# Gate and up of one feed-forward as seven block products a pair of tiles, its down projection in three rounds

## What was changed

In the second feed-forward the first pair of hidden tiles is done as before. For each of the other ten pairs (`STEPS`), the product of 256 hidden features by 1024 inputs by 512 tokens is cut in two along each dimension, and the four quarters of the result are formed from seven products of quarters (Strassen's scheme in Winograd's form) instead of eight. Each of the seven (`form`) covers gate and up, four blocks each with three products, so it has 24 matmuls of 256 columns, and a pair has 168. Sums and differences of the weight quarters are made by GpSimd in the landed weights (`s_forms`), those of x once, by GpSimd (`x_forms`, from tiles that ACT scales in `scale_x`). ACT copies partial results out of PSUM (`snapshot`), DVE adds to them (`add_to`) and scales. Split weights have three slots of 8 blocks instead of two of 11. Weights come by groups of 2 MB, one for each pair and two for each round of down, in two alternating buffers. Down runs in three rounds, over 8, 8 and 6 hidden tiles, after steps 3, 7 and 10, each adding to x; the hidden tiles then need 8 tiles of room (`turn_hi`, `turn_lo`). Loops of this feed-forward are unrolled. The diff, cut to its core:

```diff
+ROUNDS = (((0, 8), (1, 2, 3)), ((8, 8), (4, 5, 6, 7)), ((16, 6), (8, 9, 10)))
+STEPS = KF // 2 - 1
+FORMS = 7
+H = T // 2
+WP = KD * P
+CONV = (1,)
...
+MADE_AS = {3: 1, 4: 2, 2: 3, 5: 4}
...
+            W_AT[U_FFN[ffn] + j] = j % 3 * WP
+            W_FREE[U_FFN[ffn] + j] = U_FFN[ffn] + j - (2 if j > 1 else 1)
...
-        w_hi = sb("w_hi", [P, 2, KH2 * P], F32R)
-        w_lo = sb("w_lo", [P, 2, KH2 * P], F32R)
+        w_hi = sb("w_hi", [P, 3 * WP], F32R)
+        w_lo = sb("w_lo", [P, 3 * WP], F32R)
...
+        def form_source(s, m):
+            return {0: quarter(s, 0, 0), 1: quarter(s, 0, 1), 2: quarter(s, 0, 0), 3: as_form(s1), 4: quarter(s, 1, 0),
+                    5: quarter(s, 0, 1), 6: quarter(s, 1, 1)}[m]
...
+                if g == 0:
+                    sp.wait_ge(qk_done, 8 * NQ)
+                    sp.wait_ge(c_qk_done, NQ)
+                elif g == 1:
+                    sp.wait_ge(lo_ready, U_FFN[ffn] + 4)
+                else:
+                    sp.wait_ge(lo_ready, group_units(ffn, g - 2)[-1] + 1)
...
+            def form(ffn, s, m):
+                q, n = q_of(ffn, s), u_form(ffn, s, m)
+                bank = ps_s[:, (s + 1) % 2 + 2 * (m in (1, 3, 5)), :]
+                if m < 2 and s < 3:
+                    pe.wait_ge(up_scaled if m else gate_scaled, TILES_BEFORE[ffn] + s)
+                elif m == 0:
+                    pe.wait_ge(last_scaled, q - 1)
+                elif m == 1:
+                    pe.wait_ge(added, 3 * q - 3)
+                elif m == 2:
+                    pe.wait_ge(snapped, 3 * q + 1)
+                elif m == 3:
+                    pe.wait_ge(added, 3 * q + 1)
+                elif m == 4:
+                    pe.wait_ge(snapped, 3 * q + 2)
+                elif m == 5:
+                    pe.wait_ge(snapped, 3 * q + 3)
+                elif m == 6:
+                    pe.wait_ge(added, 3 * q + 2)
+                pe.wait_ge(lo_ready, n + 1)
+                for j in range(2):
+                    for k in range(4):
+                        if m in (0, 1, 5):
+                            at = (k + 4 * (m > 0)) * T + (0 if m == 5 else H)
+                            x_hi, x_lo = xg_hi[:, at:at + H], xg_lo[:, at:at + H]
+                        else:
+                            t = {3: 0, 2: 1, 4: 2, 6: 3}[m]
+                            x_hi, x_lo = quarters_of_x(xt_hi)[:, t, k, :], quarters_of_x(xt_lo)[:, t, k, :]
+                            if s == 1 and m == 2 and j == 0 and k % 2 == 0:
+                                pe.wait_ge(xt_lo_ready, 2 * CONV.index(ffn) + k // 2 + 1)
+                        at = (4 * j + k) * P
+                        last_mm = three(bank[:, j * H:(j + 1) * H], weight(w_hi, n, at, at + P), weight(w_lo, n, at, at + P),
+                                        x_hi, x_lo, m in (0, 1, 3) and j == 0 and k == 0, j == 1 and k == 3,
+                                        skip_group_check=True)
+                last_mm.then_inc(unit_done, 1)
+            def down_round(ffn, version_out, r):
+                c, many, last_step = CONV.index(ffn), ROUNDS[r][0][1], ROUNDS[r][1][-1]
+                def blocks(d, tiles):
+                    n = u_down(ffn, r, d)
+                    for k in tiles:
+                        last_mm = three(ps_y[:, d % 2, :], weight(w_hi, n, k * P, (k + 1) * P), weight(w_lo, n, k * P, (k + 1) * P),
+                                        tile_of(turn_hi, k), tile_of(turn_lo, k), k == 0, k == many - 1)
+                    return last_mm
+                if r == 0:
+                    pe.wait_ge(act_lo_ready, TILES_BEFORE[ffn] + 2)
+                pe.wait_ge(turn_lo_ready, q_of(ffn, last_step))
+                for d in range(2):
+                    if r:
+                        pe.wait_ge(part_added, 2 * KD * c + KD * r - KD + d + KD - 1)
+                    pe.wait_ge(lo_ready, u_down(ffn, r, d) + 1)
+                    blocks(d, range(many - 2))
+                pe.wait_ge(turn_lo_ready, q_of(ffn, last_step) + 1)
+                for d in range(2):
+                    blocks(d, range(many - 2, many)).then_inc(unit_done, 1)
+                for d in range(2, KD):
+                    if r < 2:
+                        pe.wait_ge(part_added, 2 * KD * c + KD * r + d - 1)
+                    else:
+                        pe.wait_ge(x_ready, KD * version_out + d - 1)
+                    pe.wait_ge(lo_ready, u_down(ffn, r, d) + 1)
+                    blocks(d, range(many)).then_inc(unit_done, 1)
...
+            def scale_x(ffn, c, gain):
+                x = x_t[:, :].rearrange("p (h k c) -> p h k c", h=2, k=4)
+                for h in range(2):
+                    for k in range(2):
+                        at = gain + 4 * h + 2 * c + k
+                        last = nc.scalar.activation(scaled_x(c)[:, h, k, :], x[:, h, 2 * c + k, :], ACT.Copy,
+                                                    scale=cols[:, at:at + 1])
+                last.then_inc(x_scaled, 1)
+            def x_forms_high(ffn, c):
+                act.wait_ge(t_made, 2 * CONV.index(ffn) + c + 1)
+                copy(quarters_of_x(xt_hi)[:, :, 2 * c:2 * c + 2, :], differences(c)).then_inc(xt_hi_ready, 1)
...
+            def snapshot(ffn, s, m, dst):
+                act.wait_ge(unit_done, u_form(ffn, s, m) + 1)
+                copy(dst, ps_s[:, (s + 1) % 2 + 2 * (m == 3), :].rearrange("p (m c) -> p m c", m=2)).then_inc(snapped, 1)
+            def step(ffn, s):
+                q, n = q_of(ffn, s), u_form(ffn, s, 0)
+                follows = s not in [steps_[0] for _, steps_ in ROUNDS]
+                split(n + 2)
+                if follows:
+                    pair_of_silu(q - 1)
+                if s == 1:
+                    act.wait_ge(xt_lo_ready, 2 * CONV.index(ffn) + 2)
+                else:
+                    act.wait_ge(pair_product, q)
+                snapshot(ffn, s, 0, pair_gu[:, :, 0, H:T])
+                split(n + 3)
+                if follows:
+                    pair_high(ffn, s - 1)
+                split(n + 4)
+                snapshot(ffn, s, 2, pair_gu[:, :, 0, 0:H])
+                split(n + 5)
+                snapshot(ffn, s, 3, pair_gu[:, :, 1, 0:H])
+                split(n + 6)
+                split(n + 7)
+                split(n + 8)
+            def down_round(ffn, version_out, gain, r):
+                s = ROUNDS[r][1][-1]
+                pair_of_silu(q_of(ffn, s))
+                for d in range(KD):
+                    split(u_down(ffn, r, d) + 2)
+                    if d == 0:
+                        pair_high(ffn, s)
+                    if r == 2:
+                        take_x(version_out, d, gain, d % 2)
             def square_tokens(h, q):
                 act.wait_ge(x_landed[NQ * h + q], 16)
                 at = NQ * h + q
...
+            def add_to(ffn, s, m, dst):
+                dve.wait_ge(unit_done, u_form(ffn, s, m) + 1)
+                dve.wait_ge(snapped, 3 * q_of(ffn, s) + {1: 1, 4: 3, 5: 2}[m])
+                tt(dst, in_halves(ps_s[:, (s + 1) % 2 + 2 * (m != 4), :]), dst, ALU.add).then_inc(added, 1)
+            def scale_last(ffn, s):
+                dve.wait_ge(unit_done, u_form(ffn, s, 6) + 1)
+                tt(pair_gu[:, :, 1, H:T], in_halves(ps_s[:, (s + 1) % 2, :]), rstd_of(H, 2), ALU.mult).then_inc(last_scaled, 1)
+            def product(q):
+                dve.wait_ge(pair_silu, q + 1)
+                dve.wait_ge(pair_scaled, 2 * q + 2)
+                dve.wait_ge(last_scaled, q + 1)
+                tt(work[:, :, :], pair_gu[:, 0, :, :], pair_gu[:, 1, :, :], ALU.mult).then_inc(pair_product, 1)
+            def pair_low(ffn, s):
+                q = q_of(ffn, s)
+                at = (2 * s - ROUNDS[round_of(s)][0][0]) * T
+                dve.wait_ge(turn_hi_ready, q + 1)
+                tt(turn_lo[:, at:at + 2 * T], work[:, :, :].rearrange("p a t -> p (a t)"), f32(turn_hi[:, at:at + 2 * T]),
+                   ALU.subtract).then_inc(turn_lo_ready, 1)
+            def step(ffn, s):
+                q, n = q_of(ffn, s), u_form(ffn, s, 0)
+                follows = s not in [steps_[0] for _, steps_ in ROUNDS]
+                if follows:
+                    scale_last(ffn, s - 1)
+                split(n + 2)
+                if follows:
+                    product(q - 1)
+                split(n + 3)
+                add_to(ffn, s, 1, pair_gu[:, :, 0, H:T])
+                split(n + 4)
+                if follows:
+                    pair_low(ffn, s - 1)
+                dve.wait_ge(added, 3 * q + 1)
+                c11 = pair_gu[:, :, 0, H:T]
+                tt(c11, c11, rstd_of(H, 2), ALU.mult).then_inc(pair_scaled, 1)
+                split(n + 5)
+                split(n + 6)
+                add_to(ffn, s, 4, pair_gu[:, :, 1, 0:H])
+                split(n + 7)
+                add_to(ffn, s, 5, pair_gu[:, :, 0, 0:H])
+                dve.wait_ge(added, 3 * q + 3)
```

(183 more changed lines are left out.)

159 lines of the change are left out of this document (132 added, 27 removed).

## The program it belongs to

```python
D_MODEL, SEQ, D_FF, DEPTH = 1024, 512, 2816, 2

def swiglu(h, wg, wu, wd):
    return (jax.nn.silu(h @ wg) * (h @ wu)) @ wd

def reference(x, ...):                       # x: (1, 512, 1024) float32
    for layer in range(DEPTH):
        h = rms_norm(x, ffn_norm[layer, 0])
        x = x + 0.5 * swiglu(h, ffn_w_gate[layer, 0], ffn_w_up[layer, 0], ffn_w_down[layer, 0])
        h = rms_norm(x, mix_norm[layer])
        x = x + (hybrid_mixer(h, ...) if layer % 2 == 0 else pool_mixer(h, ...))
        h = rms_norm(x, ffn_norm[layer, 1])
        x = x + 0.5 * swiglu(h, ffn_w_gate[layer, 1], ffn_w_up[layer, 1], ffn_w_down[layer, 1])
    return x
```

## The kernel as it stood

| quantity | before |
|---|---|
| time, median of three | 1744.32 us |
| span of the profiled execution | 1744.6 us |
| PE busy (share of the span) | 1731.3 us (99%) |
| PEld busy (weight loads) | 1415.9 us (81%) |
| DVE busy | 821.2 us (47%) |
| ACT busy | 576.3 us (33%) |
| POOL (GpSimd) busy | 120.0 us (7%) |
| chain that ended last, share of PE | 97% |
| DMA, mean over the span | 94 GB/s |

### Profiler output for the unedited kernel

How to read it: one execution, slowest core, us unless ns; L and a number is a source line. 1 busy time by engine, 2 the same in 40 slices (tenths; PEclk the granted TensorE clock), 3 DMA queues, 4 the chain that set the end, 5 groups by cost and what they waited for, 6 DMA issues and landing times.

```text
span 1744.6 us, 21647 instructions
## 1 busy us (share of the span) xinstructions
PE 1731.3 (99%) x8052; PEld 1415.9 (81%) x8052; DVE 821.2 (47%) x1014; ACT 576.3 (33%) x796; POOL 120.0 (7%) x115
## 2 busy tenths in 40 slices
PE   8999999999999999999999999999999999999999
PEld 6888888887876688888888888888888888888887
DVE  5544443337788554444433254444332654444323
ACT  5333333233337443333322233333222533333211
POOL 0500000112014210000001000000011000000000
PEclk9999999999999999999999999999999999999999
DMA  6333343353420033333333233333332233333331
GB/s 180 104 97 96 96 115 92 94 123 76 100 64 26 18 102 98 97 96 96 111 103 103 81 96 97 96 96 103 106 95 70 85 97 96 96 96 114 100 99 48
DMA packets 321904, 163.93 MB, mean 94 GB/s; under 512 B 15140, under 2 KB 320264, under 8 KB 321864
## 3 DMA queue, kind: packets, MB, share of 16 engines
q1 hardware_dynamic: 321288, 162.92, 32.6%
q10 hardware_dynamic: 576, 0.48, 0.1%
HBM read 160.89 MB, written 2.10 MB: 93 GB/s over the span
## 4 chain that ended last, share of the span: by engine, by line
PE 97%; DVE 1%; DMA 1%; ACT 0%; issue 0%; ACTq 0%; SPq 0%; POOL 0%; DVEq 0%
PE ps_s L546 21%; PE ps_s L547 21%; PE ps_s L548 21%; PE ps_y L546 9%; PE ps_y L547 9%; PE ps_y L548 9%; PE ps_s L855 1%; PE ps_y L884 1%; PE ps_aux L904 1%; DMA x_in<-in_x 0%; PE ps_stat L741 0%; PE ps_s L852 0%; DVE w_lo L1435 0%; PE ps_s L778 0%; DMA partner<-work 0%
## 5 line engine op out<-in xcount | busy, mean ns | idle before, releaser
L1435 DVE TENSOR_TENSOR w_lo<-raw,w_hi 128x1024 fp32r<-128x1024 f32 (+2 forms) x272 | 357.7, 1315 | 717.7 <-ACT w_hi L1073 717.4
L546 PE MATMUL ps_s<-xg_hi,w_hi 128*128 128x512 f32 x1568 | 614.6, 392 | 0.2 <-DVE w_lo L1435 0.2
L548 PE MATMUL ps_s<-xg_hi,w_lo 128*128 128x512 f32 x1568 | 610.9, 390 | 0.0
L547 PE MATMUL ps_s<-xg_lo,w_hi 128*128 128x512 f32 x1568 | 610.9, 390 | 0.0
L1073 ACT CAST w_hi<-raw 128x1024 fp32r<-128x1024 f32 (+2 forms) x274 | 306.9, 1120 | 568.5 <-PE ps_y L548 290.5
L546 PEld LDWEIGHTS ps_s<-xg_hi,w_hi 128*128 128x128 f32 x1568 | 294.6, 188 | 64.7 <-issue 1.7
L547 PEld LDWEIGHTS ps_s<-xg_lo,w_hi 128*128 128x128 f32 x1568 | 294.6, 188 | 61.7 <-issue 1.4
L548 PEld LDWEIGHTS ps_s<-xg_hi,w_lo 128*128 128x128 f32 x1568 | 294.5, 188 | 61.0
L546 PE MATMUL ps_y<-act_hi,w_hi 128*128 128x512 f32 x695 | 270.9, 390 | 0.0
L548 PE MATMUL ps_y<-act_hi,w_lo 128*128 128x512 f32 x695 | 270.7, 389 | 0.0
L547 PE MATMUL ps_y<-act_lo,w_hi 128*128 128x512 f32 x695 | 270.7, 389 | 0.0
(11 more groups left out here) (321 smaller groups left out, 942.3 us busy)
## 6 DMA issues: line engine op xcount, KB each, us to landing
raw<-in_ffn_w_gate SPq DMA_DIRECT2D x88, 512.0 KB, 3.9
raw<-in_ffn_w_up SPq DMA_DIRECT2D x88, 512.0 KB, 3.9
raw<-in_ffn_w_down SPq DMA_DIRECT2D x64, 704.0 KB, 4.5
raw<-in_hyb_w_in SPq DMA_DIRECT2D x18, 512.0 KB, 3.9
x_in<-in_x SPq DMA_DIRECT2D x8, 256.0 KB, 6.4
w_raw<-in_hyb_cmp_w SPq DMA_DIRECT2D x4, 512.0 KB, 6.3
raw<-in_hyb_w_in SPq DMA_DIRECT2D x8, 256.0 KB, 3.7
raw<-in_hyb_w_out SPq DMA_DIRECT2D x16, 128.0 KB, 2.9
```

Of the source, the lines that this page charges most:

```text
L546: mm(bank, hi, x_hi, start=first, stop=False, **kw)
L547: mm(bank, hi, x_lo, start=False, stop=False, **kw)
L548: return mm(bank, lo, x_hi, start=False, stop=last, **kw)
L1435: tt(w_lo[:, n % 2, 0:size], raw[:, n % 4, 0:size], f32(w_hi[:, n % 2, 0:size]), ALU.subtract).then_inc(lo_ready, 1)
```

## Measured

Run time went up by 1.1%.

The change made the kernel slower: 1764.39 us against 1744.44 us for the kernel before on the same chip, a ratio of 1.0111 with a 95% interval of 1.0096 to 1.0125, about 20 us. The span of the profiled execution is 1762.3 us.

The account below looks back on a forecast made before the run. PE was taken as the bound, 97% of the chain of waits: 1744.3 - 15.6 saved over ten pairs + 3 for start and ends of rounds = about 1732 us, in 8 of 10 cases between 1726 and 1750.

Parts of the forecast that it names:

- What bounds the kernel (TensorE): Where the change acts, PE is the bound: 97% of the chain of waits, with the other engines idle around it.
- The saving of 15.6 us: Ten pairs: 168 matmuls at 0.120 us (20.2 us) replace 96 at 0.226 us (21.7 us), saving 1.56 us a pair.
- All fit, DVE with a fifth to spare: Per pair, DVE's 16 us, ACT's near 12 us and GpSimd's 11.4 us each stay under PE's 20.2 us.
- The strongest way to the other side: GpSimd and DVE slow each other on SBUF, or DVE's order binds: 3 us late per pair, near 1760 us; slower 0.15.
- GpSimd: four sums, twice 1.42 us each: GpSimd's four weight sums of 128x1024 in each pair: twice 1.42 us each, 11.4 us in all.
- 3 us for the start and the ends of rounds: Added loss: 1 us at the start, GpSimd queueing x's differences and first weight sums; 2 us at ends of rounds.

## Looking back

### Why the prediction was wrong

**The main cause.** VectorE's instructions with both inputs in SBUF and GpSimd's sums ran one at a time, each waiting until the other's was finished, and the change put about 10 us of GpSimd sums beside each of ten pairs. A split of 128x1024 that takes 1.22 us alone took 2.95 us in the mean of the 14 that met a sum, and the subtraction that makes the low part of the hidden tiles, 1.22 us alone, 3.42 us. With the sums of the second to the tenth pair cut to a sixteenth and all else kept, the kernel took 1745.95 us against 1746.53 us for the kernel before beside it, a ratio of 0.9998 where the change has 1.0111; with as much GpSimd work added again on a buffer that nobody waits for, 1769.31 us. The measured 1764.4 us lie 32 us above the forecast 1732 us: late third and sixth forms inside the rounds account for about 17 us of it, the start of the stage for most of the rest.

The Trainium skill states it as a rule, in "SBUF — State Buffer", section "Who interferes with whom": a VectorE instruction with two SBUF inputs contends with a GpSimd instruction that reads SBUF, and the later one waits for the whole instruction of the other; one with at most one SBUF input (outside the two-port modes) does not. By that rule, the trace agrees: 2.96 us and 3.42 us against 1.22 us for two SBUF inputs, and 0.69 us with and without GpSimd for the addition that takes one input from PSUM.

**What bounds the kernel (TensorE): right for the kernel before, wrong for the stage as changed.** TensorE's share of the chain of waits fell from 97% to 87%.

**The saving of 15.6 us, from 0.226 us a matmul of 512 columns and 0.120 us of 256: right where TensorE does not wait.** With the sums small, a round of four pairs took 80.6 us, 20.16 us a pair, against 21.8 us before: 16.6 us over ten pairs. The pool mixer of the kernel before, where the 0.120 us was read, was a good measure of what 256 columns cost.

**"All fit, DVE with a fifth to spare": the step that failed.** The prediction added up the work of each engine for a pair (VectorE 16 us, ScalarE 12 us, GpSimd 11.4 us), held each sum against the 20.2 us of a pair, and gave the copies and sums a margin of a microsecond or more. VectorE's own work was even less than thought (14.6 us a pair), but while GpSimd's sums ran it also waited: its operations took 19.3 us a pair in the round of four (77.2 us), in a queue where each link has a deadline. So a third form started about 1.1 us late and a sixth about 2.15 us late, and a pair that had both took 23.8 us. Those of VectorE's operations that read only SBUF, 11.9 us of the 14.6 us, had to be added to GpSimd's 9.6 us (four sums of 2.4 us) and not set beside them. That gives an estimate of 21.5 us where a pair has 20.2 us, though not every sum met an operation of VectorE.

That the two engines cost each other time could be read from the kernel before, though seldom: they hardly met there (in the middle of the third feed-forward GpSimd was not busy at all for over 50 us), but in the first feed-forward a split of 128x1024 beside a GpSimd product took 2.13 us instead of 1.22 us. The prediction named the danger and put nothing for it into its sum.

**The strongest way to the other side: the right cause, with another path.** It said that GpSimd and VectorE might slow each other on SBUF, with a sum of 5.5 us, 3 us lost in each of ten pairs and 1760 us as the time; a slower kernel was given a chance of 0.15. It was 1764.4 us, but GpSimd's sums stayed at 2.4 to 3.4 us and no cast is seen waiting for one. VectorE's operations were what grew, four pairs lost both waits, three lost only the shorter one, and the start lost most of the rest. That 1760 us lies close is luck in part.

**"GpSimd: four sums, twice 1.42 us each": too long.** They took 2.4 us each when nothing stood in their way.

**3 us for the start and the ends of rounds: mis-sized.** The prediction put one for the start and two for the ends of rounds. The ends cost next to nothing: down took 120.1 us against 119.7 us. The start cost about 16 us: 8.7 us in the first pair and 7.4 us more in the first of the ten (72.5 us for the round, less 60.5 us and less 4.6 us for the stalls of its other two pairs). Of these, about 7 us went when GpSimd's differences of x and its sums for the first of the ten pairs were made small too (1739.21 us). In the rest a chain shows that the prediction left out: eight scalings of x on ScalarE (5.1 us) ahead of the root of the mean square, which came 3.6 us later than before, then a reciprocal of 3.35 us on VectorE and a late split. With the scalings moved behind the root that first stall went, the waits at the first two forms grew, and the kernel took 1766.75 us. TensorE's granted clock was 0.93 and 0.86 in the two windows of 25 us around these stalls and full in the round of four behind. After 2.3 us between two starts, eight matmuls of 512 columns started 0.43 us apart, the lower of the clock's two levels, 1.2 GHz, instead of 0.226 us at 2.4 GHz:

```profile
655.17 0.47 PE L721 MATMUL ps_s<-xg_hi,w_hi 128*128 128x512 f32 x1 [1.95 <-DVE w_lo L1807]
...
656.02 0.63 PE L721 MATMUL ps_s<-xg_hi,w_hi 128*128 128x512 f32 x1
656.45 0.63 PE L722 MATMUL ps_s<-xg_lo,w_hi 128*128 128x512 f32 x1
656.88 0.63 PE L723 MATMUL ps_s<-xg_hi,w_lo 128*128 128x512 f32 x1
```

How the 9 us that are left split among these was not taken apart.

### What to carry to other kernels

Before work is given to an idle GpSimd, read which of VectorE's operations beside it take both inputs from SBUF: for those, add the times of the two engines instead of comparing each with the span, and look in the trace for the few places where the two already meet. A count of columns that falls by an eighth gave 7.6% of a pair's time here (21.8 to 20.16 us), which a few late operations of 1 to 2 us on the helper engines can eat; what they do in a pair must end before its deadline, not only fit the sum. VectorE's share of the span before the change (47%) did not tell how it would do beside a GpSimd that had been idle until then.

### What the runs showed of the hardware

- VectorE and GpSimd took turns by whole instructions, and both ways: GpSimd's sum of 2.40 us took 3.27 us where a split of VectorE was under way.
- Where the source was in PSUM, VectorE's operations of 128x512 took 0.68 to 0.69 us with or without GpSimd, in all 14 additions of the changed kernel that met it. A reciprocal of one SBUF input took 3.35 us beside GpSimd's differences of x and 3.35 us in the kernel before, where GpSimd was at rest.
- A matmul cost 0.226 us at 512 columns and 0.120 us at 256: halving the columns left 53% of the time.
